# The short convolution one attention step later on VectorE, and the first attention's queries and keys stored by residue

### What does this kernel compute?

```python
ATTN_PAIRS = ((128, 1), (512, 4), (2048, 16))

def dilated_window_attention(q, k, v, window, dilation, slopes):
    # query t attends keys t, t-d, ..., t-window
    ...
    scores = jnp.einsum('bnqrhd,bnkrhd->bnrhqk', qb, kk) * (HEAD_DIM ** -0.5)
    ...

def short_conv_mixer(h, w_in_a, conv_w, conv_b):
    S = h.shape[1]
    b, cg, xin, z = jnp.split(h @ w_in_a, 4, axis=-1)
    y = cg * xin
    yp = jnp.pad(y, ((0, 0), (CONV_K - 1, 0), (0, 0)))
    conv = conv_b + sum(conv_w[k] * yp[:, k:k + S] for k in range(CONV_K))
    return b * conv * jax.nn.silu(z)
```

### What does the change do?

The three taps of the convolution (`taps`) run in the step after the one that emptied xin, behind that step's `back`, and the last product (`conv_out`) one step after cz. In the first attention ScalarE writes all queries and the keys of groups 1 and 2 by residue (128 tokens of residue 0, then 1, 2, 3), reading PSUM with a stride of 4, and the score matmuls take 128 adjacent columns. The keys of group 0 stay in token order.

```diff
-                        nc.scalar.activation(qk_tile(p % 2, i), psum[:, b], ACT.Copy,
+                        out, src = qk_tile(p % 2, i), psum[:, b]
+                        if i != 3:
+                            out, src = out.rearrange("p (r n) -> p r n", r=4), src.rearrange("p (n r) -> p r n", r=4)
+                        nc.scalar.activation(out, src, ACT.Copy,
                                              scale=HD ** -0.5 if i < 3 else 1.0).then_inc(bk_free[b], 1)
...
-                        nc.tensor.matmul(qk_out(n, 0), qk_tile(p % 2, 0)[rows, r::4], qk_tile(p % 2, 3)[rows],
+                        same = slice(r * P, (r + 1) * P)
+                        nc.tensor.matmul(qk_out(n, 0), qk_tile(p % 2, 0)[rows, same], qk_tile(p % 2, 3)[rows],
                                          start=True, stop=True)
                         for g in (1, 2):
-                            last = nc.tensor.matmul(qk_out(n, g), qk_tile(p % 2, g)[others, r::4],
-                                                    qk_tile(p % 2, 3 + g)[others, r::4], start=True, stop=True)
+                            last = nc.tensor.matmul(qk_out(n, g), qk_tile(p % 2, g)[others, same],
+                                                    qk_tile(p % 2, 3 + g)[others, same], start=True, stop=True)
...
                             nc.vector.tensor_tensor(ypad[:, 2:], cg, psum[:, 7], ALU.mult).then_inc(bk_free[7], 1)
                             dve.drain().then_inc(cg_free, 1)
+
+                    def taps(m):
                             nc.vector.tensor_scalar(acc, ypad[:, 0:S], pcol("conv_w", m), pcol("conv_b", m),
                                                     ALU.mult, ALU.add)
                             for tap in range(1, 3):
...
-                        elif kind == "cz":
+
+                    def conv_out(m):
                             dve.wait_ge(cz_in, m + 1)
                             nc.vector.tensor_tensor(yc[:, m], acc, zs, ALU.mult)
                             dve.drain().then_inc(yc_in, 1)
...
                         if n + 1 < NU:
                             back(n + 1)
+                        if kind_of(n - 1) == "xin":
+                            taps(slots[n - 1][1])
+                        elif kind_of(n - 1) == "cz":
+                            conv_out(slots[n - 1][1])
                         evacuate(slots[n])
+                        gate_conv(slots[n])
```

More of the change, by code:

```diff
@@ L1814, in evacuate, with gate_conv @@
                             dve.drain()
-                        elif kind == "cb":
+                    def gate_conv(job):
+                        kind, m = job
+                        if kind == "cb":
                             dve.wait_ge(w_used, at[job] + 1)
```

### What did one profiled run look like?

How to read it: one execution, slowest core, us unless ns; L and a number is a source line. 1 busy time by engine, 2 the same in 40 slices (tenths; PEclk the granted TensorE clock), 3 DMA queues, 4 the chain that set the end, 5 groups by cost and what they waited for, 6 DMA issues and landing times. The chain is left out here.

```text
span 3404.4 us, 40627 instructions
## 1 busy us (share of the span) xinstructions
PE 3213.3 (94%) x14940; PEld 2498.5 (73%) x14940; DVE 1657.0 (49%) x2762; ACT 1056.5 (31%) x2020; POOL 1537.9 (45%) x875
## 2 busy tenths in 40 slices
PE   8999999999997989999999999898999898989998
PEld 7886997777774867676778878675555686768886
DVE  4752003334343055555531254426887799647741
ACT  2112113333325144444430122474666300321111
POOL 6664563333332334433356655730001365556664
PEclk9999999999998889999999999999999899999999
DMA  4233222223235122222233323311111122222321
GB/s 161 94 104 124 93 94 81 87 82 104 87 106 183 59 84 75 93 69 90 91 108 115 113 76 99 122 56 44 50 50 50 56 93 81 78 77 93 99 97 58
DMA packets 88198, 304.52 MB, mean 89 GB/s; under 512 B 9697, under 2 KB 11233, under 8 KB 87874
## 3 DMA queue, kind: packets, MB, share of 16 engines
q1 hardware_dynamic: 80496, 286.86, 25.0%
q10 hardware_dynamic: 6818, 12.59, 1.1%
q0 software_dynamic: 688, 2.49, 0.2%
HBM read 293.25 MB, written 5.51 MB: 88 GB/s over the span
## 5 line engine op out<-in xcount | busy, mean ns | idle before, releaser
L614 PE MATMUL psum<-arena_r,arena_r 128*128 128x512 f32 (+2 forms) x3120 | 1231.7, 395 | 43.1 <-DVEq L3119 13.2
L604 POOL TENSOR_SCALAR arena_r<-ring 128x1024 fp32r<-128x1024 f32 x431 | 462.7, 1073 | 1734.1 <-PE psum L616 1241.3
L615 PE MATMUL psum<-arena_r,arena_r 128*128 128x512 f32 (+2 forms) x3120 | 1206.8, 387 | 0.0
L616 PE MATMUL psum<-arena_r,ring_r 128*128 128x512 f32 (+1 forms) x3088 | 1195.6, 387 | 0.0
L606 POOL TENSOR_TENSOR ring_r<-ring,arena_r 128x1024 fp32r<-128x1024 f32 x431 | 1065.1, 2471 | 65.4 <-issue 9.7
L614 PEld LDWEIGHTS psum<-arena_r,arena_r 128*128 128x128 f32 x3120 | 594.4, 191 | 181.5 <-issue 38.1
L615 PEld LDWEIGHTS psum<-arena_r,arena_r 128*128 128x128 f32 x3120 | 594.6, 191 | 116.8 <-issue 4.1
L616 PEld LDWEIGHTS psum<-arena_r,ring_r 128*128 128x128 f32 x3088 | 584.6, 189 | 119.3
L1232 DVE SCALAR_TENSOR_TENSOR arena<-arena,con,psum 128x512 f32<-128x512 f32 x64 | 47.9, 748 | 417.5 <-PE psum L1157 417.5
L2480 PE MATMUL psum<-arena,ring 128*128 128x512 f32 x512 | 235.1, 603 | 14.4 <-ACT arena L2569 14.3
L2480 PEld LDWEIGHTS psum<-arena,ring 128*128 128x128 f32 x512 | 94.8, 194 | 114.5 <-issue 114.5
(11 more groups left out here) (406 smaller groups left out, 4035.0 us busy)
## 6 DMA issues: line engine op xcount, KB each, us to landing
ring<-in_weights SPq DMA_DIRECT2D x535, 512.0 KB, 3.3
gate_store<-arena ACTq DMA_DIRECT2D x13, 256.0 KB, 2.1
arena<-arena ACTq DMA_DIRECT2D x20, 128.0 KB, 3.5
arena<-in_x_t SPq DMA_DIRECT2D x8, 256.0 KB, 6.0
arena<-gate_store ACTq DMA_DIRECT2D x1, 2048.0 KB, 9.1
out_t<-arena SPq DMA_DIRECT2D x8, 256.0 KB, 2.2
arena<-gate_store ACTq DMA_DIRECT2D x1, 1280.0 KB, 7.0
arena<-in_w_ck POOLq DMA_DIRECT2D x1, 1024.0 KB, 7.9
```

The costliest lines, as they stand in the source:

```text
L604: nc.gpsimd.tensor_scalar(hi_part(t), src, 1.0, 1.0, ALU.mult, ALU.mult)
L614: nc.tensor.matmul(out, w_hi, a_hi, start=start, stop=False)
L615: nc.tensor.matmul(out, w_hi, a_lo, start=False, stop=False)
L616: return nc.tensor.matmul(out, w_lo, a_hi, start=False, stop=stop)
```

### How fast was the old version?

| | before |
|---|---|
| median of 3 runs | 3410.95 us |
| the profiled execution, its own time | 3406.2 us |
| its span in the profile | 3404.4 us |
| TensorE matmul busy | 3213.3 us (94%) |
| VectorE busy | 1657.0 us (49%) |
| first attention, 600 to 900 us: TensorE busy in each 100 us, clock | 99.61, 98.74, 99.19 us; 1.00 |
| second attention, 1207 to 1735 us: TensorE busy, clock | 495.55 of 528 us; 0.96 |
| 1300 to 1310 us: TensorE busy, clock | 6.65 of 10 us; 1.00 |
| 1310 to 1320 us: TensorE busy, clock | 9.35 of 10 us; 0.66 |
| 1320 to 1330 us: TensorE busy, clock | 10.00 of 10 us; 1.00 |
| 1380 to 1390 us: TensorE busy, clock | 9.09 of 10 us; 0.83 |

### What did the forecast say?

The prediction took TensorE to set the pace where both parts act; closed holes 32, less 3 for new waits, plus 14 for the clock and 23 for first-attention scores made 66 us, so 3345 us, range 3322 to 3369.

### What happened to the run time?

Run time went down by 1.8%.

The kernel after takes 3347.57 us (median of 4 runs, 3345.88 to 3348.79) against 3411.39 us for the kernel before (4 runs, 3407.53 to 3412.52): a ratio of 0.9815, 95% interval 0.9803 to 0.9827, or 64 us less.

The account below looks back on a forecast made before the run.

Parts of the forecast that it names:

- The holes: Second attention, step behind xin: all eight TensorE idle stretches of about 4 us should close, 32 us.
- new waits: Second attention: small waits that might newly appear once the idle stretches close, perhaps 3 us taken off the gain.
- The division 2 us early, the taps in idle time at about 2 us: Second attention: probabilities ready some 2 us before the projection tile ends; taps fill VectorE's free time, about 2 us instead of 4.
- The clock: Second attention: most of TensorE's granted clock lost behind each idle stretch comes back, 8 times 1.8, or 14 us.
- The first attention: Unit's scores bounded by streaming, near 0.83 us instead of 1.23: 0.4 us for each of 57 units, 23 us.
- ScalarE's copies: Rival: strided copies of 48 tiles slow from 0.6 to about 2.4 us, some 3430 us in all; slower given 0.03.
- The sum: Whole kernel: 32 - 3 + 14 + 23 = 66 us gained, so 3345 us.

### Why was the prediction right, and where two of its terms were not?

The forecast was 3345 us (3322 to 3369), faster; measured were 3347.57 us against 3411.39.

**The cause.** The main cause of the 64 us, for some 50 of them, is that VectorE no longer meets GpSimd's subtraction of the weight tiles; the other 12 come from the score matmuls of the first attention. In the kernel before, this operation of 2.40 us started at 1301.01 us and the last two taps at 1301.22, and they took 3.57 us instead of 1.58; the distance terms started late for it (the division comes behind them), and the division then met the next subtraction (1308.01 to 1310.41) and took 3.03 us instead of 0.94. Together 4.0 us in each of the eight pairs, and TensorE's hole was 4.0 us. With the old order kept and only that first subtraction held back until the division was done, the kernel took 3359.9 us instead of about 3410 and the second attention 483.1 us instead of 533.0: the same as with the new order alone (3358.2 and 483.1 us). The order of taps and division matters little without the meeting: with the taps ahead of the division, but behind the distance terms, the kernel took 3351.3 us against 3347.6, 4 us more. The Trainium skill states the rule in "SBUF — State Buffer", section "Who interferes with whom": VectorE and GpSimd share a port pair of SBUF, and a VectorE instruction with two SBUF inputs (if GpSimd's reads SBUF), or in a two-port mode (`tensor_scalar` can be), waits out the whole GpSimd instruction if that began first. The trace agrees: the taps and the division wait (0.75 to 2.74 us for one tap of 512 columns), while in the same traces the distance terms, which read PSUM, keep 0.75 us while GpSimd subtracts from 1235.50 to 1237.90.

**The holes: right.** The prediction gave 32 us for eight holes and took 3 off for new waits. They closed to nothing, so there were no new waits. The prediction named GpSimd's subtraction as what slows the division, but for the taps, which it forecast at 2 us instead of 4 in their new place, it gave no reason; the runs show the meeting in both, 2.0 us each, and that without it the holes are gone even in the old order.

**The division 2 us early, the taps in idle time at about 2 us: right.** Measured: 1.95 us early, 2.2 us for three taps, and 1.78 us of idleness left behind them.

**The clock: right in kind, low in size.** It was given 14 us. The second attention became 49.8 us shorter, of which the holes are 32.3; the remaining 17.5 us belong to matmuls that ran behind a hole at a lower granted clock (mean 0.96 before, 0.99 after). As an estimate from the granted clock in stretches of 10 us, what it lacked to full speed was 21.7 us before and 3.1 us after, 18.6 us less. With the 3 us for new waits that never came, this part was put at 43 us and is 51.6 us when made alone.

**The first attention: the mis-sized term.** The prediction gave 0.4 us for each of 57 units, 23 us, because streaming 1,536 columns at the projection's rate of 512 in 0.227 us would bound the scores at 0.83 us. With the residue order alone the kernel became 11.7 us faster (8 to 16), and a unit's scores went from 1.23 to 1.05 us; 0.18 us over some 60 units is 11 us. The step that failed is that rate and that sum: streaming does bound the scores after the change, but at another rate and along a shorter chain. The trace after shows the two passes of 512 columns of group 0 on one half of TensorE's rows and, at the same time, the four passes of 128 columns of groups 1 and 2 on the other half, so the 1,536 columns do not follow one another; and a score pass of 512 columns takes 0.43 us and not 0.227 (in the second attention of the kernel after such passes start at 1235.15 us and the next at 1235.58). Two long passes are 0.86 us, and with 0.19 us for the first load and the handing over that is the 1.05 measured. The trace before already held this: in the second attention two passes of 256 columns start together at 1329.06 us, two more at 1329.38 and the next at 1329.59, 0.21 us for 256 columns. With half of the short passes' columns left out the scores still took 1.05 us, as the long passes had not changed.

The 0.18 us are, by the same rows, about 0.13 for the first weight load, behind which the first long pass must wait (the second one starts 0.53 us after it instead of 0.66), and about 0.05 for the short passes, which with a stride ended 0.05 us behind the long ones and now end 0.4 us ahead of them. With the keys' stride alone put back the scores took 1.09 us, which fits: 0.14 us for the queries and 0.04 for the keys.

**ScalarE's copies**, which the prediction feared most, cost nothing: 598 ns with the stride and 597 without.

**The sum.** 66 us were forecast and 64 measured, but two errors nearly cancel: with the convolution's part alone the kernel gained 51.6 us, 9 more than its terms of 43, and with the residue order alone 11.7 us, 11 less than its 23. That the time of 3345 us is so near is in part luck; the direction and the mechanism of the second attention are not.

### What carries over to other kernels?

Before moving work because it stands in the way, look at how long its instructions last: when the same instruction takes 0.75 us in one place and 2.74 in another, look for another engine whose instruction overlaps the long one. A wait put on that engine can be worth as much as a new order (50 us here, from holding back eight subtractions that nobody needed yet). Work without a deadline belongs behind work with one, and both, where they take their inputs from SBUF, away from GpSimd's subtractions; here GpSimd's start is tied to the end of TensorE's tile, so those moments can be read from one period of the trace. For matmuls, take the time of a pass from a pass of the same kind in the trace, see which passes run at the same time on different rows, and add up only the chain that ends last.

### What did the runs show of the hardware?

- A hole of 4.0 us in TensorE costs more than itself: from 1310 to 1320 us the granted clock was 0.66 of full speed, between its levels of 1.2 and 2.4 GHz, and the eight holes cost 17.5 us on top of 32.3. Short ones left the clock alone: with the taps ahead of the division, holes of 0.27 us and one of 1.5 us were left, the clock behind them stayed at 1.00, and 3.3 us of holes cost 4.7 us of the stage (487.9 against 483.2); what the other 1.4 us are stays open.
- Score passes on different halves of TensorE's rows run at the same time, and a pass of these fp32 matmuls takes 0.43 us for 512 columns (0.21 for 256), where one of the projection, whose operands are split in high and low parts, takes 0.23.
- An fp32 weight load of 128 columns takes 0.33 us when its operand is read at a stride of 4, and 0.19 us when it is adjacent. The Trainium skill, in "TensorE: Matmul & The Clock Gate", section "LDWEIGHTS (loading the stationary operand)", puts a load at its columns over 1.2, in ns, by estimate 107 ns here. Adjacent loads follow one another after 0.11 us in the trace, which agrees, and strided ones do not keep to it: they follow after 0.21 to 0.24 us (three of them, grouped, last 0.80 us and adjacent ones 0.41).
- A stride of 4 on the moving side costs a pass about as much: the 128-column matmuls last 0.40 us instead of 0.27. A unit's scores take only 0.04 us more, because these passes run beside the long ones.
- ScalarE reads 512 columns of PSUM at a stride of 4 as fast as in order: 598 and 597 ns.
